# State space stage: all drives ahead of the reads, sums in place, gain factors in the tables, gated products between the reads, fewer filler matmuls in the routing

### Which function is being tuned?

```python
def s5_mixer(h, ...):
    # 64 groups x 16 channels, one complex state of 64 per group
    bu = einsum(u, bb)                       # the drive, real and imaginary
    h_t = a * h_(t-1) + bu_t                 # associative_scan
    y = einsum(hr, cr) - einsum(hi, ci) + d_skip * u
    y = gelu(y)
    zv, zg = split(y @ w_glu + b_glu, 2)     # 1024 x 2048
    return zv * sigmoid(zg)

def hier_moe(h, ...):
    # logits -> group -> top 2 experts; y += gate * (silu(a) * v) @ w_e_out[e]
```

### Which lines change?

The drive tables and the table within the chunks (w_drive, toep) are multiplied by the norm's gain as they leave PSUM; the skip entry of gain_g becomes a product. The input u is no longer multiplied by gain and mask on VectorE in 16 operations: VectorE multiplies one half of each group by a mask (4 operations), ScalarE the other (4). turn_back writes its sums into m_rot in place of z_in and has no wait for the scans. All four drives stand ahead of read(0). The products of the first two columns blocks of the gated linear unit with groups 0 and 1 are issued between the reads. Six filler matmuls stand ahead of drive(0); the routing has 3 and 5 fillers in each layer where it had 5 and 7.

```diff
 def turn_back(n):                                   # GpSimd
     pool.wait_ge(in_ok, 4 * n + 4)
-    if n:
-        pool.wait_ge(scan_ok, 2 * n)
-    g.tensor_tensor(z[0], both(0, 0), both(1, 1), ALU.add).then_inc(z_ok, 1)
-    g.tensor_tensor(z[1], both(0, 1), both(1, 0), ALU.subtract).then_inc(z_ok, 1)
+    g.tensor_tensor(both(0, 0), both(0, 0), both(1, 1), ALU.add).then_inc(z_ok, 1)
+    g.tensor_tensor(both(0, 1), both(0, 1), both(1, 0), ALU.subtract).then_inc(z_ok, 1)
...
 magnitudes(0)                                       # ScalarE
 magnitudes(1)
+act.wait_ge(u_ok5, NT)
+for n in range(NQ):
+    a.activation(group(u_g[:, 1, :, :, :], n), group(u_all, n), ACT.Copy, scale=cmask[:, 1:2]).then_inc(mag_ok, 1)
...
 if what == "drive":                                 # VectorE, in layer 0's experts
-    v.tensor_copy(w_drive[...], bank[1][:, :])
+    v.tensor_tensor(w_drive[...], bank[1][:, :], bc(gain_g[:, 0, js], (P, 4, 2 * 64)), ALU.mult)
...
-        ins = v.tensor_copy(dst[r, :, 16 * l:], src[r, :, 0:16 * (LC - l)])
+        ins = v.tensor_tensor(dst[r, :, 16 * l:], src[r, :, 0:16 * (LC - l)],
+                              bc(gain_g[r, 0, 8 * n:8 * n + 8], (32, 8, 16 * (LC - l))), ALU.mult)
...
 for n in range(NQ):                                 # VectorE, start of S5
-    for g_ in range(2):
-        for t in range(NT):
-            tt(four(u_g[:, g_, :, t, :]), four(u_all[:, t, :, :]), bc(gain, (P, 2, 4, 32)), ALU.mult)
+    v.tensor_scalar(group(u_g[:, 0, :, :, :], n), group(u_all, n), cmask[:, 0:1], None, ALU.mult)
...
-run_on(6, 5, res[:, 0, 0:512])                      # TensorE, routing
+run_on(6, 3, res[:, 0, 0:512])
...
-run_on(6, 7, res[:, 0, 0:512])
+run_on(6, 5, res[:, 0, 0:512])
...
+def gated(b, n=None):                               # TensorE, S5
+    slot = w_here(("glu", b))
+    for t in range(NT):
+        for k in (n, 4 + n) if n is not None else range(KD):
+            ins = mm(bank[2 * b + t][:, :], yT5[:, k, t * P:(t + 1) * P], ring_w[:, slot, k, :],
+                     start=(k == 0), stop=(k == KD - 1))
+        if n in (None, NQ - 1):
+            ins.then_inc(glu_ps, 1)
+def early(b, n):
+    pe.wait_ge(in_ok, 4 * (3 + b))
+    pe.wait_ge(yt_ok, 2 * n + 2)
+    gated(b, n)
+run_on(0, 6, ident[:, :].unsqueeze(1).to_broadcast((P, 4, P)))
 drive(0)
 drive(1)
-for n in range(NQ):
-    within(n)
-    read(n)
-    if n + 2 < NQ:
-        drive(n + 2)
-    turn(n)
-pe.wait_ge(yt_ok, 2 * NQ)
-for b in range(4):
-    ...
+within(0)
+drive(2)
+drive(3)
+read(0)
+turn(0)
+within(1)
+read(1)
+turn(1)
+within(2)
+early(0, 0)
+read(2)
+early(0, 1)
+turn(2)
+within(3)
+early(1, 0)
+read(3)
+early(1, 1)
+turn(3)
+for n in (2, 3):
+    for b in range(2):
+        early(b, n)
+for b in (2, 3):
+    gated(b)
```

More of the change, by code:

```diff
@@ L183, in trunk @@
         gain_d = sb("gain_d", [P, 2 * KD])
-        gain_g = sb("gain_g", [P, 3, NS5])
+        gain_g = sb("gain_g", [P, 2, NS5])
         delta16 = sb("delta16", [P, 16])
@@ L332, in trunk @@
         u_g = sb("u_g", [P, 2, NS5, NT, 32], stack=s5)
-        u_all = sb("u_all", [P, NT, NS5, 32], stack=s5)
-        z_in = sb("z_in", [P, 2, 512], stack=s5)
+        u_all = sb("u_all", [P, NS5, NT, 32], stack=s5)
         g_out = sb("g_out", [P, 2, 512], stack=s5)
         s5.close()
-        prods = u_all[:, :, :, :].rearrange("p t j i -> p (t j i)").rearrange("p (a m h x) -> p a m h x", a=2, m=2, h=2)
+        prods = u_all[:, :, :, :].rearrange("p j t i -> p (j t i)").rearrange("p (a m h x) -> p a m h x", a=2, m=2, h=2)
         ring_vf = ring_v[:, :, :, :].rearrange("p s k n -> p (s k n)")
-        m_rot = ring_vf[:, 0:4096].rearrange("p (b a h j m n) -> p b a h j m n", b=2, a=2, h=2, j=4, m=2)
+        m_rot = ring_vf[:, 0:4096].rearrange("p (b a m h j n) -> p b a m h j n", b=2, a=2, m=2, h=2, j=4)
         mag_tab = ring_vf[:, 4096:5120].rearrange("p (b h j n) -> p b h j n", b=2, h=2, j=4)
@@ L343, in trunk @@
         u_flat = u_g[:, :, :, :, :].rearrange("p g j t i -> p (g j t i)")
+        group = lambda ap, n: ap.rearrange("p (h j) t i -> p h (j t i)", h=2)[:, :, 4 * n * NCH:(4 * n + 4) * NCH]
         glu_y, glu_z = u_flat[:, 0:2048], u_flat[:, 2048:4096]
@@ L758, in turn_back @@
                     pool.wait_ge(in_ok, 4 * n + 4)
-                    if n:
-                        pool.wait_ge(scan_ok, 2 * n)
-                    both = lambda a_, m: m_rot[:, n % 2, a_, :, :, m, :].rearrange("p h j n -> p (h j) n")
-                    z = [z_in[:, m, :].rearrange("p (j n) -> p j n", n=NCH) for m in range(2)]
-                    g.tensor_tensor(z[0], both(0, 0), both(1, 1), ALU.add).then_inc(z_ok, 1)
-                    g.tensor_tensor(z[1], both(0, 1), both(1, 0), ALU.subtract).then_inc(z_ok, 1)
+                    both = lambda a_, m: m_rot[:, n % 2, a_, m, :, :, :].rearrange("p h j n -> p (h j n)")
+                    g.tensor_tensor(both(0, 0), both(0, 0), both(1, 1), ALU.add).then_inc(z_ok, 1)
+                    g.tensor_tensor(both(0, 1), both(0, 1), both(1, 0), ALU.subtract).then_inc(z_ok, 1)
                 def states(n):
@@ L1439, in folded @@
                 by_k = lambda m: gain_g[:, m, :].rearrange("p (k q) -> p k q", q=4)
-                for m in range(2):
-                    v.tensor_scalar(by_k(m), ps[:, 0], cmask[:, m:m + 1], None, ALU.mult).then_inc(fold_ok, 1)
-                v.tensor_copy(by_k(2), ps[:, 1]).then_inc(fold_ok, 1)
+                v.tensor_copy(by_k(0), ps[:, 0]).then_inc(fold_ok, 1)
+                v.tensor_copy(by_k(1), ps[:, 1]).then_inc(fold_ok, 1)
+                dve.wait_ge(fold_ok, 6)
+                v.tensor_tensor(gain_g[:, 1, :], gain_g[:, 0, :], gain_g[:, 1, :], ALU.mult).then_inc(fold_ok, 1)
             def drive_powers(n):
@@ L1479, in table @@
                 if what == "drive":
-                    v.tensor_copy(w_drive[:, 8 * n + 4 * w:8 * n + 4 * w + 4, :, :].rearrange("p j m q -> p (j m q)"),
-                                  bank[1][:, :]).then_inc(tab_ok, 1)
+                    js = slice(8 * n + 4 * w, 8 * n + 4 * w + 4)
+                    v.tensor_tensor(w_drive[:, js, :, :].rearrange("p j m q -> p j (m q)"), bank[1][:, :].rearrange("p (j x) -> p j x", j=4),
+                                    bc(gain_g[:, 0, js], (P, 4, 2 * 64)), ALU.mult).then_inc(tab_ok, 1)
                     if w == 1:
@@ L1501, in skip_table @@
                 diag = xn[:, 0, 0:512].rearrange("p (j c) -> p j c", c=16)
-                c.link(v.tensor_tensor(diag, delta16[:, :].unsqueeze(1).to_broadcast((P, NS5, 16)), bc(gain_g[:, 2, :], (P, NS5, 16)), ALU.mult))
+                c.link(v.tensor_tensor(diag, delta16[:, :].unsqueeze(1).to_broadcast((P, NS5, 16)), bc(gain_g[:, 1, :], (P, NS5, 16)), ALU.mult))
                 for l in range(LC):
@@ L1510, in s5_layer, with first_heads @@
                     dve.wait_ge(xn_ok, 4 + t + 1)
-                    c.mark(v.transpose(u_all[:, t, :, :], xn[:, t, :].rearrange("p (j r) -> p j r", r=32)))
-                c.wait()
+                    v.transpose(u_all[:, :, t, :], xn[:, t, :].rearrange("p (j r) -> p j r", r=32)).then_inc(u_ok5, 1)
+                dve.wait_ge(u_ok5, NT)
+                def first_heads(n):
+                    v.tensor_scalar(group(u_g[:, 0, :, :, :], n), group(u_all, n), cmask[:, 0:1], None, ALU.mult).then_inc(u_ok5, 1)
                 for n in range(NQ):
-                    for g_ in range(2):
-                        for t in range(NT):
-                            four = lambda ap: ap.rearrange("p (h j) i -> p h j i", h=2)[:, :, 4 * n:4 * n + 4, :]
-                            gain = gain_g[:, g_, :].rearrange("p (h j) -> p h j", h=2)[:, :, 4 * n:4 * n + 4]
-                            tt(four(u_g[:, g_, :, t, :]), four(u_all[:, t, :, :]), bc(gain, (P, 2, 4, 32)), ALU.mult).then_inc(u_ok5, 1)
+                    first_heads(n)
                 dve.wait_ge(rot_ok, 2)
@@ L1525, in turn_in @@
                         for a_, tab in enumerate((rot_re, rot_im)):
-                            tt(m_rot[:, n % 2, a_, h], bank[2 * (n % 2) + h][:, :].rearrange("p (j m n) -> p j m n", j=4, m=2),
+                            tt(m_rot[:, n % 2, a_, :, h, :, :].rearrange("p m j n -> p j m n"), bank[2 * (n % 2) + h][:, :].rearrange("p (j m n) -> p j m n", j=4, m=2),
                                tab[:, j0:j0 + 4, :].unsqueeze(2).to_broadcast((P, 4, 2, NCH)), ALU.mult).then_inc(in_ok, 1)
                 def scans(n):
-                    dve.wait_ge(mag_ok, 2 * n + 2)
+                    dve.wait_ge(mag_ok, 2 * n + 2 + (NQ if n >= 2 else 0))
                     if n:
@@ L1534, in scans @@
                         dve.wait_ge(z_ok, 2 * n + m + 1)
-                        v.tensor_tensor_scan(g_out[:, m, :], mag_tab[:, n % 2].rearrange("p h j n -> p (h j n)"), z_in[:, m, :], 0.0,
+                        v.tensor_tensor_scan(g_out[:, m, :], mag_tab[:, n % 2].rearrange("p h j n -> p (h j n)"),
```

(19 more changed lines are left out.)

### What did one profiled run look like?

The page is one execution under the profiler, slowest core; times in us unless marked ns, Lnnn a source line. Parts: engine busy times, 40 slices in busy tenths (PEclk is TensorE's granted clock), DMA queues, the critical chain, the costliest instruction groups (busy, mean ns, idle before and its releaser), DMA issues.

```text
span 934.0 us, 11354 instructions
## 1 busy us (share of the span) xinstructions
PE 745.1 (80%) x4475; PEld 393.1 (42%) x4475; DVE 304.7 (33%) x768; ACT 135.4 (14%) x273; POOL 173.0 (19%) x323
## 2 busy tenths in 40 slices
PE   3999979899997975779775633899988787777894
PEld 3888568755464311344332322444642222222221
DVE  1263264422172116254433665122641211111103
ACT  2112224312121100000000200101210100001001
POOL 5010033100071599000008045100000000000000
PEclk9999989999988987899888776899799988888898
DMA  8752220002890899999999602554309999999971
GB/s 241 271 180 91 90 91 1 2 1 90 295 289 1 341 420 417 419 410 413 407 418 403 269 1 91 215 191 165 151 10 396 414 420 419 420 419 419 419 287 46
DMA packets 82633, 234.51 MB, mean 251 GB/s; under 512 B 19216, under 2 KB 19344, under 8 KB 82448
## 3 DMA queue, kind: packets, MB, share of 16 engines
q1 hardware_dynamic: 82576, 233.73, 64.5%
HBM read 232.67 MB, written 1.05 MB: 250 GB/s over the span
## 4 chain that ended last, share of the span: by engine, by line
PE 41%; issue 33%; DMA 13%; DVE 5%; POOL 4%; SPq 2%; ACT 2%; DVEq 0%; POOLq 0%
DMA ring_v<-in_w_expert_out 12%; PE bank L1900 8%; PE bank L2177 6%; PE bank L2014 5%; PE bank L1727 3%; PE bank L1973 2%; SPq L496 2%; PE bank L1684 2%; PE bank L2008 2%; PE bank L1954 1%; PE bank L1895 1%; PE bank L1744 1%; POOL ring_v L660 1%; DVE ring_v L1526 1%; PE bank L2152 1%
## 5 line engine op out<-in xcount | busy, mean ns | idle before, releaser
L1973 PE MATMUL bank<-ring_w,xe 128*32 128x512 f32 (+1 forms) x1200 | 148.3, 620 | 18.5 <-DVE xe L1592 9.6
L2014 PE MATMUL bank<-ring_v,act_gT 128*32 128x512 f32 (+1 forms) x600 | 99.6, 817 | 66.4 <-DMA ring_v<-in_w_expert_out 63.6
L1973 PEld LDWEIGHTS bank<-ring_w,xe 128*32 128x32 f32 x1200 | 35.7, 113 | 116.6 <-issue 92.6
L2014 PEld LDWEIGHTS bank<-ring_v,act_gT 128*32 128x32 f32 x600 | 24.1, 143 | 128.2 <-issue 127.5
L2022 PE MATMUL bank<-yrow,iota_slot 128*128 128x512 f32 x152 | 75.3, 620 | 0.0
L1900 PE MATMUL bank<-xT,ring_w 128*128 128x256 f32 x320 | 73.7, 394 | 1.9 <-issue 1.5
L1618 DVE TENSOR_TENSOR act_g<-act_a,bank 128x256 f32<-128x256 f32 x19 | 8.0, 421 | 205.2 <-ACT act_a L962 205.2
L605 POOL TENSOR_TENSOR rstd<-msq,neghalf 128x2 f32<-128x2 f32 x5 | 3.5, 702 | 383.9 <-DVE msq L1032 383.9
L1900 PEld LDWEIGHTS bank<-xT,ring_w 128*128 128x128 f32 x320 | 63.3, 199 | 11.6 <-issue 1.9
L2177 PE MATMUL bank<-ring_w,xn 128*128 128x512 f32 x128 | 55.2, 593 | 0.7 <-ACT xn L1008 0.7
L746 POOL TENSOR_TENSOR s5tmp<-rot_c,rot_f 128x128 f32<-128x128 f32 x64 | 27.5, 460 | 117.3 <-PE bank L2008 116.0
(11 more groups left out here) (408 smaller groups left out, 973.3 us busy)
## 6 DMA issues: line engine op xcount, KB each, us to landing
ring_w<-in_w_expert_in SPq DMA_DIRECT2D x32, 2048.0 KB, 17.9
ring_v<-in_w_expert_out SPq DMA_DIRECT2D x64, 1024.0 KB, 14.4
ring_w<-in_w_expert_in SPq DMA_DIRECT2D x40, 1536.0 KB, 19.7
ring_w<-in_w_in_even SPq DMA_DIRECT2D x7, 2048.0 KB, 8.8
ring_w<-in_w_glu SPq DMA_DIRECT2D x4, 2048.0 KB, 16.0
ring_w<-in_w_out_even SPq DMA_DIRECT2D x2, 2048.0 KB, 7.8
ring_w<-in_w_expert_in SPq DMA_DIRECT2D x4, 1024.0 KB, 18.2
res<-in_x SPq DMA_DIRECT2D x8, 128.0 KB, 2.9
```

The source lines that it names most:

```text
L1973: ins = mm(bank[0][q * rows:(q + 1) * rows, :], xe[:, k, q * rows:(q + 1) * rows], w(k), start=(k == 0), stop=(k == KD - 1))
L2014: ins = mm(bank[2 + h][q * rows:(q + 1) * rows, :], act_gT[:, k, q * rows:(q + 1) * rows], w(k, h), start=(k == 0), stop=(k == 1))
```

### What were the times without the change?

| what | value |
|---|---|
| median of 3 runs | 938.7 us (935.71 to 938.96) |
| profiled execution, own time | 935.9 us |
| its span | 934.0 us |
| mean granted TensorE clock | 0.901 |
| TensorE busy | 745.1 us (80%) |
| granted clock, 572 to 595 us | 0.70 |
| granted clock, 595 to 650 us | 1.00 |
| granted clock, 662.2 to 669.1 us | 0.63 |
| granted clock, 669.1 to 690.3 us | 1.00 |
| DMA share, 700 to 900 us | 1.02 (414 GB/s) |

### Did it help?

Change in run time: -2.3%.

| | before | after |
|---|---|---|
| median of 4 runs | 938.8 us | 914.25 us |
| ratio | | 0.9765 (95% interval 0.9731 to 0.9799) |
| span of the profiled execution | 934.0 us | 912.6 us |
| start to the first gather | 278.3 | 279.9 |
| first gather to the end of layer 0's last combination | 244.0 | 247.1 |

The kernel is 24.6 us faster. The traces' own difference is 21.4 us. The stage gave 26.7 us and the second routing 3.3 us; both expert layers, which the diff hardly touches, took 3.1 and 3.9 us more. (The start is longer by 1.6 us: 1.0 us less in the first routing and 2.6 us more ahead of it; that part is the same code, and over the eight traces its length spread from 251.2 to 256.8 us.)

A forecast was written before the change was run, and what follows sets the result against it. The prediction took the engine chain, then TensorE, to bound the state space stage, and DMA the expert stages. Its terms gave 938.7 - 24 - 4.4 = 910.3 us, taken as 911, between 900 and 925.

The forecast's parts named there:

- the sums' wait for the scans: State space stage: a group's sums waited for the scans of the group before, so one group took 17.4 us.
- Period of 9.3 us, last states 18 us earlier: State space stage: scans 4.25, products 2.4, rotation 2.4 us give 9.3 per group; last states near 573 us, not 590.6.
- The shorter masking: State space stage: shorter masking gives 1.5 us, counted in the last states coming 18 us earlier.
- TensorE then becomes the limit, 24 us in the stage: End of state space stage: TensorE's remaining work from 573 us ends near 626 us, where it was 650: 24 us less.
- early gated products: State space stage: sixteen of 64 gated products, 0.86 us each, move into gaps, saving 13.8 us at best.
- Fewer fillers in the routing (matmuls that only keep TensorE busy), 4.4 us: Both routings: fillers outlasted the selection; 1.7 us counted twice in the second, 1 us in the first, 4.4 us less.
- That the earlier starts come through whole in the expert layers: Expert stages: bound by DMA whose stream starts with the first block, so earlier starts shorten the time in full.
- The sum: Whole kernel: 938.7 less 24 for the stage and 4.4 for the routings gives 910.3 us, taken as 911.

### Why was the prediction right about the time, and where its steps failed?

The kernel became 24.6 us faster (938.8 to 914.25 us, ratio 0.9765), where 911 us had been predicted.

**Main cause.** TensorE used to compute the drives of groups 2 and 3 of the state space stage behind the reads of groups 0 and 1. With nothing but those two drives moved ahead of the first read, the old kernel took 916.25 us (ratio 0.9769, interval 0.9735 to 0.9802), 20.2 us less than before. With them put back behind the reads, the new one took 929.1 us. Before, one ring went through three engines, and its pieces add up to the period of a group, 17.4 us: TensorE's read of a group (1.9), the drive queued behind it (3.7), VectorE's rotation of that drive (2.4), the scans of the group before (2.5), GpSimd's sums (4.4) and its states (2.5), for which the next read waits. The rows of before (start and duration in us, engine, line, operation; in brackets the idle time before it and what ended that):

```profile
548.86 1.98 PE L2152 MATMUL bank<-ring_w,hs 64*64 64x64 f32 x64 [11.68 <-POOL hs L772]
...
550.77 3.68 PE L2127 MATMUL bank<-u_g,ring_w 128*64 128x64 f32 x64
...
554.50 0.69 DVE L1526 TENSOR_TENSOR ring_v<-bank,ring_w 128x512 f32<-128x512 f32 x1 [9.25 <-PE bank L2127]
...
556.90 2.33 DVE L1535 TENSOR_TENSOR_SCAN g_out<-ring_v,z_in 128x512 f32<-128x512 f32 x2
...
563.77 1.26 POOL L771 TENSOR_TENSOR hs<-u_all 128x512 f32<-128x512 f32 x1
...
566.31 1.99 PE L2152 MATMUL bank<-ring_w,hs 64*64 64x64 f32 x64 [10.06 <-POOL hs L772]
```

With the drives ahead, the ring is gone, and the period is the work of VectorE alone, 9.1 us. The rest of the change shortened the stage (from layer 0's last combination to the last gated product) by another 9.9 us, 111.0 to 101.1, but hardly shows in the time, 914.25 us, since a side effect told below took some 8 us back.

**That the sums' wait for the scans made the 17.4 us: wrong.** The prediction took the wait as the cause, and named in half a sentence that the drives no longer queue behind the read. It read the wait from GpSimd's row at 559.38, which said that it sat idle for 10.6 us and was then released by the scan. True, but the scan itself came late: VectorE had waited 9.25 us for the drive, as its row at 554.50 above says. With that wait put back in the new kernel the period was 9.1 us and the time 911.6 us; with the sums in place and without the wait, but the drives behind the reads, it was 17.3 us. The 4.4 us of the sums did stand in the old ring, but taking them out gained nothing there: scans and sums took 6.9 us one after the other, and without the wait the scans and products beside the sums took 6.7.

**Period of 9.3 us, last states 18 us earlier: right in size, in part by luck.** 9.05 us and 18.3 us were measured (68.3 to 50.0 us behind the end of layer 0's experts). The estimate took 4.25 us for a pair of scans beside GpSimd and 2.4 us for the products behind them. A pair took 3.4 to 3.5 us in the repeating groups and the products 3.3, since GpSimd's sums reach into them: two misses that cancel. The Trainium skill (SBUF — State Buffer, "SBUF: two separate sides") says that VectorE and GpSimd share a pair of ports which one instruction holds whole while the other waits, where VectorE reads two inputs from SBUF and GpSimd reads SBUF too; the trace agrees, since GpSimd's sum takes 1.28 us beside a rotation out of PSUM and 2.1 to 2.2 us beside a scan. Which of VectorE's operations GpSimd's sums run beside made no difference to the period: 9.05 us beside the scans, 9.1 beside the products. The shorter masking, put at 1.5 us, measured 1.6: the first rotation began 12.3 us behind the end of layer 0's experts before and 10.7 after.

**TensorE then becomes the limit, 24 us in the stage: right, a little low.** The stage shrank from 127.8 to 101.1 us, 26.7. Without the early gated products (all 64 behind the last group) it took 112.3 us, so they hide 11.2 of their 13.8 us; the kernel then took 922.3 us. Both numbers hold the cost of the clock. In the new kernel the granted clock was 0.50 from 552 to 566.8 us and 0.68 from there to 572, where the first early products ran, and the 64 products took 57.8 us together instead of 55.2; without the early ones the 64 took 57.6.

**Fewer fillers in the routing (matmuls that only keep TensorE busy), 4.4 us: not shown by the time.** The trace after has the two routings 3.3 and 1.0 us shorter. But with all fillers back the kernel took 913.1 us (0.9744, interval 0.9705 to 0.9784), not to be told from 914.25, and its second routing was as short, 22.9 us. There the fillers' own stretch was 2.6 us longer (13.0 against 10.4), and the matmuls ahead of it 2.6 us shorter (9.9 against 12.4) at a granted clock of 0.98 against 0.77. That the clock can fall at another moment is what the step left out. Over all eight traces the second routing took 22.9 to 26.2 us with all fillers and 20.0 to 22.9 with fewer, so some gain is likely; its size stays open.

**That the earlier starts come through whole in the expert layers: wrong.** These layers took 3.1 and 3.9 us more, and their weights arrived at 409 instead of 419 GB/s. A buffer's start address did this: gain_g had become one row (128 bytes) shorter, and all tensors behind it had moved. With the row given back, unused, so that ring_w again starts at a multiple of 512 bytes, the second layer's stream ran at 420 GB/s and the kernel took 905.6 us (0.9664, interval 0.9632 to 0.9697). Nothing in the prediction looked at what a smaller tensor does to the addresses of those behind it. The Trainium skill (DMA: Bandwidth & Descriptors, "How a descriptor splits into AXI transactions") says that a descriptor which starts off a multiple of 256 bytes has its first transaction begin at the boundary below, at extra cost. By that rule the shifted ring would be slower; the two rates agree in sign. That the extra transaction is the mechanism no run here shows, and the packets in the traces speak against it as the whole account. In the second expert layer a packet of 4 KiB took 163.7 or 163.8 ns on average in the five traces with the shifted ring and 159.5 to 160.4 in the other three. But the three transfers before the layer's last one go to ring_v, which starts at byte 16512 in all kernels, and their packets slowed as well, 163.1 to 163.6 against 159.7 to 159.8 ns; and the layer's first two transfers, into ring_w, had a median of 159 ns in all eight. The mechanism stays open.

**The sum.** 28.4 us had been predicted and 24.6 were measured. In the traces the stage gave 26.7 and the routings 4.3 us, the expert layers took 7.0 us, and 2.6 us lay in code that was not changed: 21.4. The total came near because a stage that gave more than forecast, fillers whose gain is not settled and an unforeseen loss of some 8 us (914.25 less 905.6) balanced; it was not right in every step.

### What carries over to other kernels?

When a row says that an engine waited for another, follow the releaser back to what *it* waited for before saying what sets the period. Work that depends on nothing recent belongs ahead, in an in-order engine, of work that waits for the loop; here that was one reordering and 20 us, where the whole change gave 24.6, and some 32 with ring_w's address kept. After any change to the size of a buffer, compare the start addresses and the DMA rate of the stages where the stream is the limit, even where the diff does not touch them.

### What did the runs show of the hardware?

128 bytes of shift in the start of a 96 KiB ring in SBUF (80896 to 80768), with all tensors behind it, cost the weight stream 2.5% of its rate, 420 to 409 GB/s, and the kernel some 8 us. In the steady slices of the second expert layer the five traces with the ring at 80768 have 408 to 411 GB/s, and the three with it at 80896 have 414 to 421. Transfers into a second ring, which had not moved, slowed too (163.1 to 163.6 against 159.7 to 159.8 ns for a packet of 4 KiB).

TensorE's clock fell to 0.5 in stretches of short bursts of 64x64 and 128x64 matmuls with pauses of some microseconds, and the same 64 products took 55.2 or 57.6 us by the clock that they met. Between the last gated product and the end of the router's narrow matmuls the granted clock was 0.77 to 1.00 in the eight traces, and that stretch took 12.4 to 9.7 us with it.
